# Four RMS norms of a streaming encoder: squares on ACT, their sum on GpSimd, one mean product on TensorE, given later in the stream

## The edit

- ACT makes the squares of norms 0 to 3 (those of norm 0 were a POOL multiplication); in norm 3 the square of a tile now comes before its scaled copy.
- POOL adds the eight tiles of squares into the first, seven additions per norm, each waiting for the one before. Its DMA issues at the start now come before this work.
- PE makes one product with the sum in place of eight. It comes after three chunks in norms 0 and 2 (before: after none and two), after the first dense chunk in norm 1, and after all eight logits products in norm 3. Norm 4 stays as it is.
- In norms 0 and 2 DVE makes the low parts of the next two chunks ahead of the reciprocal (before: in norm 2 alone).
- At the start five PSUM banks are cleared at once in place of two; the other three are cleared after the first four low parts (before: six banks after the first).

```diff
--- before.py
+++ after.py
@@ -162,7 +162,6 @@
                     g += [("pv", l, 2 * h + j)]
             g += [("branch", l, h, b, j) for j in range(4)]
     g += [("out", l, j) for j in range(DT)]
-    g += [("norm", 2 * l + 1)]
     return g
 
 
@@ -198,14 +197,14 @@
 
 def number_groups():
     g = Groups()
-    g.add(mixer_groups(0))
+    g.add(mixer_groups(0) + [("norm", 1)])
     for u in range(DENSE_UNITS + 1):
         if u < DENSE_UNITS:
             g.add(groups_in(("dense", u)))
         if u:
             g.add(groups_out(("dense", u - 1)))
     g.add(mixer_groups(1))
-    g.add([("logits",)] + [("htok", 0, h) for h in range(2)] + [("columns",)] + [("htok", n, h) for n in (1, 2) for h in range(2)] + [("counts",)])
+    g.add([("logits",), ("norm", 3)] + [("htok", 0, h) for h in range(2)] + [("columns",)] + [("htok", n, h) for n in (1, 2) for h in range(2)] + [("counts",)])
 
     g.next = 6
     g.add([("norm", 4)])
@@ -406,7 +405,7 @@
         state_stored = sem("state_stored")
         pool_step = sem("pool_step")
         zeroed = sem("zeroed")
-        squared = sem("squared")
+        squared, summed = sem("squared"), sem("summed")
         h_ready = sem("h_ready")
         layer_in = [sem(f"layer_in{i}") for i in range(6)]
         bias_loaded = sem("bias_loaded")
@@ -663,13 +662,19 @@
                 pool.dma_start(bias[:, :, :], bias_t[l]).then_inc(bias_loaded, 16)
                 pool.dma_start(bias2[:, :, :], bias_s[l]).then_inc(bias2_loaded, 16)
 
-            for k in range(DT):
-                pool.wait_ge(x_in[k // 2], 16)
-                nc.gpsimd.tensor_tensor(sq[:, k, :], x[:, k, :], x[:, k, :], ALU.mult).then_inc(squared, 1)
+            def sum_squares(n):
+
+                for k in range(1, DT):
+                    pool.wait_ge(squared, DT * n + k + 1)
+                    if k > 1:
+                        pool.wait_ge(summed, (DT - 1) * n + k - 1)
+                    nc.gpsimd.tensor_tensor(sq[:, 0, :], sq[:, 0, :], sq[:, k, :], ALU.add).then_inc(summed, 1)
+
             bias_tiles(0)
             layer_inputs(0)
             pool.dma_start(rw[:, :, :], router.rearrange("(k p) e -> p k e", p=P)).then_inc(layer_in[5], 16)
             pool.dma_start(rb[:, :], router_b.broadcast_to([P, EXPERTS])).then_inc(layer_in[5], 16)
+            sum_squares(0)
             for l in range(2):
                 pool.wait_ge(qk_ready, 8 * (l + 1))
                 pool.dma_start(k_t[l].rearrange("(j p) t -> p j t", p=P), key_t[:, :, :]).then_inc(keys_stored, 16)
@@ -683,12 +688,15 @@
                 if l == 0:
                     layer_inputs(1)
                     bias_tiles(1)
+                    sum_squares(1)
+                    sum_squares(2)
             pool.wait_ge(rows_stored, 32)
             pool.wait_ge(keys_stored, 32)
             pool.wait_ge(values_stored, 32)
             pool.wait_ge(state_stored, 64)
             pool.wait_ge(top_ready, 18)
             nc.gpsimd.memset(y_rows, 0.0).then_inc(y_cleared, 1)
+            sum_squares(3)
             pool.wait_ge(rows_written, 48)
             for job in range(MAX_JOBS):
                 pool.wait_ge(slot_row_ready, job + 1)
@@ -761,10 +769,10 @@
                     act.wait_ge(rows_stored, 16 * (n // 2 + 1))
                 for k in tiles:
                     tile_final(n, k)
+                    nc.scalar.activation(sq[:, k, :], x[:, k, :], ACT.Square).then_inc(squared, 1)
                     if n == 3:
                         nc.scalar.activation(h[:, k, :], x[:, k, :], ACT.Copy, scale=vec[:, VEC_FFN + DT + k:VEC_FFN + DT + k + 1]
                                              ).then_inc(plain_ready, 1)
-                    nc.scalar.activation(sq[:, k, :], x[:, k, :], ACT.Square).then_inc(squared, 1)
 
             def prime_root():
 
@@ -833,13 +841,12 @@
                     act.wait_ge(zeroed, 1)
                     prime_root()
                     scaled_high(0, range(DT))
-                    for c in range(CHUNKS):
-                        round_lead(first + c)
-                    root(n)
-                    round_lead(first + 4)
-                    round_h(n, range(0, 4))
-                    round_lead(first + 5)
-                    round_h(n, range(4, DT))
+                    round_lead(first)
+                    round_lead(first + 1)
+                    squares(0, range(0, 4))
+                    round_lead(first + 2)
+                    squares(0, range(4, DT))
+                    round_lead(first + 3)
                 else:
                     round_lead(first)
                     round_lead(first + 1)
@@ -849,10 +856,10 @@
                     scaled_high(n, range(4, DT))
                     round_lead(first + 3)
                     squares(n)
-                    round_lead(first + 4)
-                    round_lead(first + 5)
-                    root(n)
-                    round_h(n, range(DT))
+                for c in range(4, 6):
+                    round_lead(first + c)
+                root(n)
+                round_h(n, range(DT))
                 round_lead(first + 6)
                 round_lead(first + 7)
                 for j in range(BT):
@@ -1122,15 +1129,15 @@
 
             def normed(n, next_chunk):
 
-                if n == 2:
+                if n != 1:
                     low_lead(next_chunk)
                     low_lead(next_chunk + 1)
                 scale_of(n)
                 norm_tiles(GAIN[n], h_ready, h_work, range(0, 4))
-                if n != 2:
+                if n == 1:
                     low_lead(next_chunk)
                 norm_tiles(GAIN[n], h_ready, h_work, range(4, DT))
-                if n != 2:
+                if n == 1:
                     low_lead(next_chunk + 1)
                 low_h(n, range(0, 4))
                 low_lead(next_chunk + 2)
@@ -1198,7 +1205,7 @@
 
             nc.vector.memset(eps[:, :], EPS).then_inc(zeroed, 1)
             nc.vector.memset(mean_w[:, :], 1.0 / D).then_inc(zeroed, 1)
-            nc.vector.memset(psum[:, 0:2, :], 0.0).then_inc(zeroed, 1)
+            nc.vector.memset(psum[:, 0:5, :], 0.0).then_inc(zeroed, 1)
             done(nc.vector.memset(valid[:, :], 1.0))
             done(nc.vector.memset(z[:, :, 0:2], 0.0))
             settle()
@@ -1264,10 +1271,9 @@
                     for k in range(DT):
                         dve.wait_ge(x_in[k // 2], 16)
                         scaled_low(0, k)
-                    low_lead(first)
-                    nc.vector.memset(psum[:, 2:8, :], 0.0).then_inc(rest_zeroed, 1)
-                    for c in range(1, CHUNKS):
+                    for c in range(CHUNKS):
                         low_lead(first + c)
+                    nc.vector.memset(psum[:, 5:8, :], 0.0).then_inc(rest_zeroed, 1)
                 normed(n, first + CHUNKS)
                 for s, dst in (("q", q_t), ("k", key_t)):
                     for j in range(BT):
@@ -1742,10 +1748,10 @@
                 return nc.tensor.matmul(bank(("norm", n)), mean_w[:, :], sq[:, k, :], start=(k == 0), stop=(k == DT - 1))
 
             def mean(n):
+
                 take(("norm", n))
-                for k in range(DT):
-                    ins = mean_tile(n, k)
-                give(ins)
+                pe.wait_ge(summed, (DT - 1) * (n + 1))
+                give(nc.tensor.matmul(bank(("norm", n)), mean_w[:, :], sq[:, 0, :], start=True, stop=True))
 
             def score_head(l, hd):
                 if hd == 0:
@@ -1869,7 +1875,7 @@
                 scaled_here = [n for n in FIRST_CHUNK if FIRST_CHUNK[n] == c]
                 norms = [n for n in NORMED_CHUNK if NORMED_CHUNK[n] == c]
                 names = chunk_results(matrix, part)
-                if c == 1:
+                if c == CHUNKS:
                     pe.wait_ge(rest_zeroed, 1)
                 for q, name in enumerate(names):
                     take(name)
@@ -1906,10 +1912,9 @@
 
             pe.wait_ge(zeroed, 3)
             for l in range(2):
-                if l:
-                    features("q", l, 2)
+                features("q", l, 3)
                 mean(NORM_OF_LAYER[l])
-                features("q", l, BT, 2 if l else 0)
+                features("q", l, BT, 3)
                 features("k", l)
                 features("va", l)
                 for j in range(BT):
@@ -1935,28 +1940,19 @@
                 first_outs(l)
                 features("out", l, DT, 2)
                 if l == 0:
+                    lead_chunk(FIRST_CHUNK[1])
                     mean(1)
-                    for c in range(FIRST_CHUNK[1], FIRST_CHUNK[1] + 6 * DENSE_UNITS):
+                    for c in range(FIRST_CHUNK[1] + 1, FIRST_CHUNK[1] + 6 * DENSE_UNITS):
                         lead_chunk(c)
 
 
             pe.wait_ge(rwg_ready, 1)
-            take(("norm", 3))
             take(("logits",))
-
-            def logits(tiles):
-
-                for k in tiles:
-                    pe.wait_ge(x_ready, DT + k + 1)
```

(14 more changed lines are left out.)

## What the kernel has to compute

```python
def rmsnorm(x, g):
    x32 = x.astype(jnp.float32)
    y = x32 * lax.rsqrt(jnp.mean(x32 * x32, axis=-1, keepdims=True) + EPS)
    return (y * g.astype(jnp.float32)).astype(x.dtype)

for l in range(2):
    y = mixer(rmsnorm(x, norm_mix_g[l]), ...)    # norms 0 and 2; 7168 input columns, gMLP, attention, conv, merge
    x = x + y
    h = rmsnorm(x, norm_ffn_g[l])                # norms 1 and 3
    x = x + (swiglu(h, w1, w3, w2) if l == 0 else moe(h, ...))   # dense; top 2 of 8 experts
y = rmsnorm(x, final_norm_g)                     # norm 4
```

## The kernel as it stood

| | before |
|---|---|
| time, median of three runs | 1838.12 us (1832.96 to 1838.19) |
| profiled execution, its own time | 1833.54 us |
| span of the profile | 1831.8 us |
| PE busy (matmul) | 1775.1 us, 97% |
| DVE busy | 1417.9 us, 77% |
| ACT busy | 1159.5 us, 63% |
| POOL busy | 56.9 us, 3% |
| share of PE in the chain that ended last | 90% |
| mean granted TensorE clock | 0.987 |

### Its profile

One profiled execution on the slowest core, in us unless ns is written; L12 is line 12 of the kernel. 1 busy time (PEld: TensorE's weight loads), 2 busy tenths in 40 slices (PEclk: granted clock), 3 DMA queues, 4 the chain that ended last, 5 costly groups with the idle time before them and its releaser, 6 DMA issues.

```text
span 1831.8 us, 29682 instructions
## 1 busy us (share of the span) xinstructions
PE 1775.1 (97%) x10304; PEld 1573.2 (86%) x10304; DVE 1417.9 (77%) x1898; ACT 1159.5 (63%) x1535; POOL 56.9 (3%) x69
## 2 busy tenths in 40 slices
PE   8999999999999999979999999999999999999966
PEld 7999999999998999957888888888888888888855
DVE  8564567666675736549999999999999999999964
ACT  5454445333354534448887888888878888888853
POOL 3000000000000000000000000000000000000030
PEclk9999999999999999989999999999999999999987
DMA  9344544454443434458999999999999999999980
GB/s 339 132 160 137 197 151 142 165 178 161 162 159 145 139 116 161 161 221 325 381 357 378 380 375 369 366 391 368 364 388 369 378 370 362 394 369 370 394 327 26
DMA packets 75360, 495.76 MB, mean 271 GB/s; under 512 B 8443, under 2 KB 12539, under 8 KB 18188
## 3 DMA queue, kind: packets, MB, share of 16 engines
q1 hardware_dynamic: 69200, 472.68, 68.2%
q0 software_dynamic: 4736, 17.55, 2.9%
q10 hardware_dynamic: 1340, 4.37, 0.6%
HBM read 482.88 MB, written 11.69 MB: 270 GB/s over the span
## 4 chain that ended last, share of the span: by engine, by line
PE 90%; DMA 3%; DVE 2%; issue 2%; ACT 2%; POOL 1%; ACTq 0%; POOLq 0%; DVEq 0%
PE psum L2064 16%; PE psum L1882 12%; PE psum L1884 12%; PE psum L1883 12%; PE psum L2044 11%; PE psum L2046 10%; PE psum L2045 10%; DMA bias<-token_rows,slot_row 2%; PE psum L2054 1%; DVE w_lo L1146 1%; ACT w_hi L730 1%; PE psum L1742 1%; PE psum L2023 0%; DMA token_rows<-h_tok 0%; PE psum L1758 0%
## 5 line engine op out<-in xcount | busy, mean ns | idle before, releaser
L1225 DVE TENSOR_TENSOR w_lo<-ring,w_hi 128x1024 fp32r<-128x1024 f32 x448 | 540.8, 1224 | 42.8 <-ACT w_hi L815 22.1
L815 ACT ACTIVATE w_hi<-ring 128x1024 fp32r<-128x1024 f32 x448 | 472.0, 1064 | 88.6 <-PE psum L2046 70.8
L1146 DVE TENSOR_TENSOR w_lo<-ring,w_hi 128x1024 fp32r<-128x1024 f32 x218 | 266.3, 1224 | 240.2 <-ACT w_hi L730 240.1
L730 ACT ACTIVATE w_hi<-ring 128x1024 fp32r<-128x1024 f32 x218 | 230.5, 1060 | 329.4 <-PE psum L1884 325.4
L2044 PE MATMUL psum<-w_hi,h_hi 128*128 128x512 f32 x896 | 361.6, 404 | 0.8 <-issue 0.6
L2046 PE MATMUL psum<-w_hi,h_lo 128*128 128x512 f32 x896 | 351.5, 392 | 0.0
L2045 PE MATMUL psum<-w_lo,h_hi 128*128 128x512 f32 x896 | 350.6, 391 | 0.0
L1882 PE MATMUL psum<-h_hi,w_hi 128*128 128x288 f32 x1104 | 329.8, 299 | 0.0
L1883 PE MATMUL psum<-h_lo,w_hi 128*128 128x288 f32 x1104 | 325.6, 295 | 0.0
L1884 PE MATMUL psum<-h_hi,w_lo 128*128 128x288 f32 x1104 | 324.6, 294 | 0.0
L1225 DVE TENSOR_TENSOR w_lo<-spare,w_hi 128x1024 fp32r<-128x1024 f32 x224 | 270.0, 1223 | 39.7 <-ACT w_hi L815 32.4
(11 more groups left out here) (304 smaller groups left out, 2152.4 us busy)
## 6 DMA issues: line engine op xcount, KB each, us to landing
ring<-in_e_w SPq DMA_DIRECT2D x224, 1024.0 KB, 7.2
spare<-in_e_w SPq DMA_DIRECT2D x112, 1024.0 KB, 7.4
ring<-in_w_in SPq DMA_DIRECT2D x55, 1024.0 KB, 4.8
ring<-in_w SPq DMA_DIRECT2D x33, 1024.0 KB, 4.7
ring<-in_w_branch SPq DMA_DIRECT2D x12, 1024.0 KB, 4.7
ring<-in_w_out SPq DMA_DIRECT2D x8, 1024.0 KB, 4.7
sum_rows<-bias SPq DMA_DIRECT2D x7, 512.0 KB, 8.6
sum_rows<-bias ACTq DMA_DIRECT2D x6, 512.0 KB, 5.7
```

The costliest lines, as they stand in the source:

```text
L730: nc.scalar.activation(dst, src, ACT.Copy).then_inc(rounded, 1)
L815: nc.scalar.activation(w_hi[turns.buffer(c)][:, :], expert_ring[s][:, c % 2 * CHUNK_W:(c % 2 + 1) * CHUNK_W], ACT.Copy).then_inc(rounded, 1)
L1146: nc.vector.tensor_tensor(low, src, high.bitcast(f32), ALU.subtract).then_inc(split, 1)
L1225: nc.vector.tensor_tensor(w_lo[buf][:, :], expert_ring[s][:, c % 2 * CHUNK_W:(c % 2 + 1) * CHUNK_W], w_hi[buf][:, :].bitcast(f32), ALU.sub ...
```

## A guess before measuring

PE was taken to set the end (97% busy, chain on PE for 90% of the span). Gains of 1.5, 2.6, 3.0 and 1.0 us sum to 8.1 us (0.44%), giving 1830.0 us, range 1825.0 to 1835.0.

## Measured

The kernel now needs 0.61% more time.

The changed kernel took 1847.23 us (median of six runs, 1842.82 to 1849.79); the kernel before on the same chip 1835.63 us (six runs too, the three of the page before among them). The ratio is 1.0061, with an interval of 1.0045 to 1.0076: some 11 us slower, where 8 us less were forecast.

A forecast was written before the change was run, and what follows sets the result against it.

The forecast's parts named there:

- Start: At norm 0: DVE freed some 1.4 us earlier and 0.93 us of PE idling gone; 1.5 us counted after competing loads.
- Norm 1: Mean's product in layer 0 moved so the first dense chunk fills PE's 2.30 us idle stretch; a gain of 2.6 us.
- Norm 2: PE's 4.04 us of mean products shrink to about 0.5, seven additions at about 0.79 us; 3.0 of 3.5 us counted.
- sentence on the other side: Additions at twice 0.79 us keep PE waiting some 5 us, early loads eat the start; about 1837 us, slower 0.06.
- Norm 3: About two products (1.0 us) leave the path, one addition joins, logits no longer behind the mean; a gain of 1.0 us.
- the rival in the prediction: Late sum on POOL and early loads at the start undo the gains, leaving about 1837 us; slower was given 0.06.

## Afterwards

### Why the prediction was wrong

The main cause of the slowdown is the order of work on POOL at the start. Its loads of biases, caches and router weights were moved ahead of norm 0's work, were issued 8 us earlier, and took the DMA engines from the first weights. In the changed kernel the two halves of the first weight matrix took 16.1 us to land in place of 6.3, and PE's first weight product came at 20.9 us in place of 12.3. That move alone, in the kernel before, gave a ratio of 1.0056 (1.0037 to 1.0076); the whole change gave 1.0061 (1.0045 to 1.0076). With norm 0's additions put ahead of the loads in the changed kernel, and nothing else, the ratio fell to 1.0010 (0.9998 to 1.0023). Of the 13.3 us by which the profiled span grew, 10.6 arise at the start and 2.9 at norm 2.

Below, the stage of norm 1 runs from PE's first product on normed x in layer 0 to layer 1's first product that waits for x, and the stage of norm 2 from there to layer 1's first product on normed x.

- *Start: a gain of 1.5 us was forecast, as up to 2.3 us less about 0.8 for competing loads.* This is the step that failed. The competition was named and priced without a row. With the loads first alone, the first weight product came 9.2 us later and the first product on normed x 9.6; in the changed kernel the latter came 10.6 us later. The view of the DMA queues of the kernel before held the sizes: 3.2 MB of POOL's loads against the 0.5 MB that PE needs to begin, at some 290 GB/s. By these the loads take 11 us, an estimate that is near what was lost. The Trainium skill states in "DMA: Bandwidth & Descriptors", section "Issuing engines are not separate DMA queues", that DMAs started by the scalar, sync or gpsimd engine run on the same 16 DMA engines and interleave. The landing times (6.3 to 16.1 us for the weights, 9.8 to 6.9 for the bias tiles) agree.
- *Start, the gains themselves.* DVE was done with x's low parts earlier, and with the loads put behind the additions the first chunk began at 11.3 us (before 12.3); PE no longer waited ahead of the second (before 0.93 us). Yet the first product on normed x came at 40.07 us, 1.05 later than before: no net gain was left. The forecast gave two things no price. PE waited 0.81 us for the sum. And the old mean products had kept PE busy ahead of the first chunk: with them the chunk's products began every 0.13 us, with nothing ahead of it every 0.24 for its first 3.7 us, some 1.7 us more, and again every 0.13 with other products put in front.
- *Norm 1: 2.6 us forecast, by letting the first dense chunk fill the 2.30 us that PE idled ahead of the last mean product; 0.6 found.* The move did what it was meant to: the second chunk began 1.15 us behind the last low part of x, before 3.52. But PE idled 2.81 us inside the first chunk, waiting for that low part, and its granted clock behind was 0.53 for 3.6 us, where it had stayed at 1.00 behind the 2.30 us. Fifteen products at 0.24 us in place of 0.13 took some 1.7 us back. The clock was left out of the sum. It fell there in all six kernels with the new order, and where it stayed low longest (5.8 us) the stage took 0.2 us more than before.
- *Norm 2: 3.0 us of gain forecast, 2.9 us of loss found.* An addition was priced at 0.79 us, that of the old multiplication of a tile by itself. Four of the seven took that (0.79 to 0.82 us); the three that began inside a low part of DVE took 1.59 to 1.80, and the seven together 9.07 us, 1.30 each. The mean came 3.29 us late. That wait alone uses up what the shorter mean saves: where the clock stayed at 1.00 behind it the stage took 29.0 us, as before (28.9). In the changed kernel the clock went to 0.50 behind the wait, and the stage took 31.8. With eight products at the new place it was 28.9 again. The prediction's sentence on the other side named this wait, and gave it no more than the loss of the gain.
- *Norm 3: 1.0 us forecast, 0.4 found* up to the products that count the tokens; this isn't resolved, since two kernels with the same code there differ by 0.7.

So the rival in the prediction (a late sum, early loads) had the mechanisms and not their size: it ended 1 us below the kernel before, and a slowdown had a chance of 0.06. With the start put right and norm 2's mean on PE the kernel is at 1.0007 (0.9996 to 1.0018). What is left of the change neither gains nor loses anything that can be measured, though PE is busy 8 us less (1767.0 us for 1775.1). Whether the sum on POOL costs anything in the median at norm 2, once the loads are put right, stays open: of four traces with it three show 2.7 to 2.9 us more, with the clock lowered, and one 0.1, with the clock kept; and with the loads put right the medians with it and without it (1835.68 and 1836.69 us) do not differ beyond their scatter.

### What to carry to other kernels

When work moves from one engine's program to another's, look at what stood behind it there: a DMA issue that was late only because something slow stood ahead of it may have been late to good effect. Ahead of the first weights issue only what the first product needs, and price competing loads by their bytes over the measured rate (here 3.2 MB at 290 GB/s, 11 us, where 9.2 were lost). Price an operation beside the neighbours that it will have, and an idle stretch of PE with the clock that may follow it.

### What the runs showed of the hardware

- An addition of two 128x288 float32 tiles on POOL took 0.88 to 0.89 us where DVE had little to do (norm 1) and 1.47 to 1.50 us where it began inside a low part of DVE (norm 3, last three). Sometimes DVE paid: a low part took 1.84 us beside the additions at the start, and 1.22 where it began ahead of the first of them, in the changed kernel. The two groups of lines:

```profile
290.33 0.89 POOL L671 TENSOR_TENSOR rows<-rows 128x288 f32<-128x288 f32 x1 [2.60 <-ACT rows L772]
...
804.59 1.48 POOL L671 TENSOR_TENSOR rows<-rows 128x288 f32<-128x288 f32 x1 [0.26 <-ACT rows L772]
```

```profile
21.32 1.22 DVE L1153 TENSOR_TENSOR w_lo<-ring,w_hi 128x1024 fp32r<-128x1024 f32 x1 [0.52 <-ACT w_hi L738]
...
26.10 1.84 DVE L1153 TENSOR_TENSOR w_lo<-ring,w_hi 128x1024 fp32r<-128x1024 f32 x1 [0.86 <-ACT w_hi L738]
```

  The Trainium skill, "SBUF — State Buffer", section "SBUF: two separate sides", says that POOL and DVE operations with two SBUF inputs take a shared port pair in turns, each for a whole instruction. The longer times agree with that: beside the additions that began inside a low part at norm 3 the low parts kept 1.23 to 1.26 us, and at norm 2 two low parts in a row took 1.81 and 1.83 us beside additions, before 1.2 each.
- Ahead of the mean of norm 2, an idle stretch of PE of the same length was followed by clock 0.50 in three kernels (3.27 to 3.29 us: the changed one and two with the loads held back) and by 1.00 in a fourth (3.28 us, with the additions of norm 0 ahead of the loads). The length of the stretch just ahead of the product didn't tell which.
- At the start of the kernel with the loads held back the granted clock reads 1.00 while a product starts every 0.24 us, nearly twice the usual 0.13. There the spacing of the products, not that column, showed the slow pace.
